# One slab fewer in the ring of weights, one more buffer for modulation tiles

### What does this kernel compute?

```python
c_act = jax.nn.silu(c)
for i in range(DEPTH_2):                                   # 4 blocks
    mod = c_act @ ada_w[i] + ada_b[i]                      # 6 * 1024 numbers
    sh1, sc1, g1, sh2, sc2, g2 = jnp.split(mod, 6, axis=-1)
    h = modulate(rmsnorm(x, mix_norm_g[i]), sh1, sc1)
    y = mixer(h)                    # i = 0, 3: gmlp; 1: mla; 2: hgrn2
    x = x + (1.0 + g1)[:, None, :] * y
    h = modulate(rmsnorm(x, ffn_norm_g[i]), sh2, sc2)
    x = x + (1.0 + g2)[:, None, :] * conv_ffn(h, ff_w_up[i], ff_conv_w[i], ff_conv_b[i], ff_w_down[i])
return rmsnorm(x, final_g)
```

### Which lines change?

The ring of weights has 10 slabs instead of 11, and `adat` has 4 buffers instead of 3. Both take the same SBUF: a slab is 8 x 128 numbers in each partition, a modulation tile is 1024. The program is otherwise the same; all that follows from the two constants moves with them: the slab whose release SP waits for, the place of each slab in the ring and where additions are cut at its end, the tile whose completion POOL waits for, and the number of tiles that POOL issues ahead of its other loads (28 instead of 27, 148 instead of 147, 156 instead of 153 counted from the first).

```diff
 SLAB = 8
-RING = 11
-ADA_RING = 3
+RING = 10
+ADA_RING = 4
 TAIL = HEAD = 2
```

### What does the profiler show before the change?

How to read it: one execution, slowest core, us unless ns; L and a number is a source line. 1 busy time by engine, 2 the same in 40 slices (tenths; PEclk the granted TensorE clock), 3 DMA queues, 4 the chain that set the end, 5 groups by cost and what they waited for, 6 DMA issues and landing times.

```text
span 2424.1 us, 42575 instructions
## 1 busy us (share of the span) xinstructions
PE 2367.2 (98%) x16592; PEld 2069.4 (85%) x16592; DVE 1733.9 (72%) x3598; ACT 546.5 (23%) x1399; POOL 118.0 (5%) x214
## 2 busy tenths in 40 slices
PE   8999999999999999999999999999999999999998
PEld 4477999655669998999999699999789998899998
DVE  5766887447668876668996469967848986666773
ACT  2232010126420102203211332212322212203210
POOL 0000001000000000000110001111001110000000
PEclk9999999999999999999999999999999999999999
DMA  6324557531236566446877158773328875444442
GB/s 247 117 103 144 208 202 266 195 115 36 70 108 252 206 243 212 156 158 218 300 269 247 70 200 297 268 280 138 122 96 306 297 272 202 156 156 141 171 152 87
DMA packets 124340, 453.53 MB, mean 187 GB/s; under 512 B 13952, under 2 KB 16128, under 8 KB 123648
## 3 DMA queue, kind: packets, MB, share of 16 engines
q1 hardware_dynamic: 95136, 339.22, 39.9%
q0 software_dynamic: 29024, 111.75, 13.0%
HBM read 449.87 MB, written 1.05 MB: 186 GB/s over the span
## 4 chain that ended last, share of the span: by engine, by line
PE 84%; DVE 11%; DMA 2%; ACT 2%; issue 2%; DVEq 0%; SPq 0%; ACTq 0%
PE pair L597 54%; PE bank L597 29%; DMA adat<-adaw_dram 2%; DVE adat L2150 1%; DVE att_s L2007 1%; DVE arena L2002 1%; DVE rstd L1779 1%; DVE h L1782 1%; PE bank L880 1%; PE bank L986 0%; DVE arena L2094 0%; DVE arena L1880 0%; DVE arena L1884 0%; ACT h L1401 0%; DVE arena L1882 0%
## 5 line engine op out<-in xcount | busy, mean ns | idle before, releaser
L597 PE MATMUL pair<-h,ring 128*128 128x256 f32 (+1 forms) x2992 | 537.2, 337 | 9.9 <-issue 6.4
L597 PEld LDWEIGHTS pair<-h,ring 128*128 128x128 f32 x2992 | 476.4, 191 | 56.5 <-issue 8.0
L597 PEld LDWEIGHTS bank<-arena 128*128 128x128 f32 (+2 forms) x3064 | 337.2, 185 | 43.1 <-issue 23.7
L597 PE MATMUL bank<-arena 128*128 128x128 f32 (+3 forms) x3064 | 363.8, 280 | 7.9 <-ACT arena L1437 4.9
L597 PE MATMUL pair<-arena 128*128 128x128 f32 (+5 forms) x2986 | 350.9, 282 | 3.0 <-ACT arena L1409 2.1
L597 PE MATMUL pair<-arena,ring 128*128 128x128 f32 (+1 forms) x2400 | 337.5, 297 | 6.3 <-issue 3.8
L597 PEld LDWEIGHTS pair<-arena 128*128 128x128 f32 (+3 forms) x2986 | 316.3, 186 | 31.8 <-issue 22.9
L597 PEld LDWEIGHTS pair<-arena,ring 128*128 128x128 f32 x2400 | 312.3, 192 | 22.8 <-issue 6.1
L2150 DVE CUSTOM_DVE_ANT_0 adat<-adat,crow,cols 128x1024 f32<-128x1024 f32 x192 | 244.2, 1278 | 48.5 <-DMA adat<-adaw_dram 48.3
L597 PE MATMUL pair<-ring,h 128*128 128x512 f32 (+2 forms) x704 | 266.9, 535 | 3.3 <-issue 2.1
L597 PE MATMUL bank<-arena,ring 128*128 128x128 f32 x2028 | 245.7, 277 | 0.1
(11 more groups left out here) (257 smaller groups left out, 2253.6 us busy)
## 6 DMA issues: line engine op xcount, KB each, us to landing
ring<-stream_dram SPq DMA_DIRECT2D x638, 512.0 KB, 4.4
adat<-adaw_dram POOLq DMA_DIRECT2D x192, 512.0 KB, 5.1
arena<-gmrows_dram POOLq DMA_DIRECT2D x2, 2560.0 KB, 11.7
arena<-cmpw_dram POOLq DMA_DIRECT2D x1, 2112.0 KB, 9.8
x<-x_in_dram SPq DMA_DIRECT2D x2, 512.0 KB, 4.6
arena<-mem_in_dram SPq DMA_DIRECT2D x1, 1024.0 KB, 9.1
arena<-gmws_dram POOLq DMA_DIRECT2D x2, 512.0 KB, 13.8
out_dram<-h SPq DMA_DIRECT2D x4, 256.0 KB, 2.3
```

Of the source, the lines that this page charges most:

```text
L597: return nc.tensor.matmul(out, lhsT, rhs, start=start, stop=stop)
```

### How long did it take before?

| | |
|---|---|
| median of three runs | 2427.37 us (2423.33 to 2428.43) |
| the profiled execution's own time | 2426.06 us |
| its span, first to last instruction | 2424.1 us |
| TensorE, VectorE, ScalarE, GpSimd busy | 98%, 72%, 23%, 5% of the span |
| granted TensorE clock, mean | 0.999 |
| slabs, time from issue to landing | 638 of 512 KB, median 4.4 us |
| modulation tiles, time from issue to landing | 192 of 512 KB, median 5.1 us |

### What was predicted before the run?

TensorE, busy 98% of the span, was taken as the bound. Terms of 12.9 + 2.4 - 2.0 = 13.3 us on the profiled 2426.06 us gave 2439.4 us, range 2432 to 2450.

### Faster or slower?

Run time went up by 0.75%.

The changed kernel takes 2443.36 us, the median of four runs (2441.45 to 2444.95), against 2425.35 for the kernel before on the same chip (four runs, 2422.2 to 2428.43): a ratio of 1.0075 [1.0061, 1.0089], or 18.0 us more. The forecast was 2439.4 us, with a range of 2432 to 2450. The profiled execution took 2444.95 us with a span of 2443.2, which is 19.1 us more than the span before.

The account below looks back on a forecast made before the run.

Parts of the forecast that it names:

- Slab 10 late: In five down linears slab 10, issued later, stalls TensorE ahead of pair 1: 12.9 us together; no stall in cdown3.
- Slab 16 one place later: Pair 2 of the down linears: slab 16, second in its burst, costs TensorE 2.4 us in down0 and down1 together.
- The clock: Rival, sharing 0.16 with contention: the granted clock falls behind five down-linear stalls, 8.6 us in all, giving 2448 us.
- cup2: In cup2 the fourth tile buffer shortens the wait behind the gm rows' transfer: 2.0 us back, between 0 and 2.7.
- The other users of the ring: The gm_v linears' later last slab is hidden, 3.4 us without cover; sums cut at the ring's end cost nothing.
- The waits as signs: Expected profile: eleven or twelve ring waits, fewer tile waits, 2 to 3 us stalls in five downs, cup2 2 us shorter.
- The sum: Whole kernel: 12.9 + 2.4 - 2.0 = 13.3 us more, giving 2439.4 us.
- Faster, by giving back the waits for tiles: Rival, 0.04: VectorE's waits for tiles hold the kernel and the added buffer outweighs the slab; 2423.4 us at best.
- Contention: Rival, 0.16 shared with the clock: tiles sent earlier slow the down linears' late slab to 5.9 us, giving 2450 us.

Follow-up runs that it names:

- The slab alone: Changed kernel with modulation tiles back at 3 buffers (10 slabs, 3 buffers): 2446.43 us, ratio 1.0092 to the kernel before.
- the tiles ahead of the sums: Changed kernel (10 slabs, 4 buffers), VectorE doing a pair's modulation tiles before the next pair's four sums, not between them: 2422.27 us, ratio 0.9996.
- the gm rows early: Changed kernel (10 slabs, 4 buffers) with POOL sending gm_v3's rows ahead of cup2's modulation tiles, not among them: 2439.57 us, ratio 1.0063 to the kernel before.
- the tile alone: Changed kernel with 11 slabs again, keeping 4 buffers, room coming from late-loaded hg level masks: 2421.63 us, ratio 0.9988 to the kernel before.
- nine slabs: Changed kernel with one slab fewer still (9 slabs, 4 buffers): 2459.87 us, ratio 1.0148 to the kernel before.
- the gm rows early alone: Kernel before (11 slabs, 3 buffers) with only the gm rows loaded ahead of cup2's tiles: 2422.24 us, ratio 0.9993.

### Why was the prediction right, and where it was wrong?

- **Slab 10 late.** Right in mechanism, place and sign. Forecast 3.3, 3.3, 2.1, 2.1, 2.1 and nothing in cdown3, 12.9 us; measured 2.68, 2.69, 2.98, 1.51, 1.67 and nothing, 11.5. Most of the difference is the landing, for which I took one mean of 3.7: it was 3.24, 3.26, 4.47, 3.28 and 3.17 us. The working with these gives 2.85, 2.87, 2.86, 1.67 and 1.56, each within 0.2 us of the stall. The slab alone and the tiles ahead of the sums show both halves of it.
- **Slab 16 one place later.** The size was near (2.4 forecast, 2.15 waited against 0.42 before, 1.7 more), but the places were wrong. It was 1.24 and 0.40 in cdown1 and cdown2, where I had nothing, and 0.30, 0.21 and 0 in down0, down1 and cdown0. The slab landed 5.3 to 6.7 us after issue and not 4.5; and in the three downs where the clock had fallen, TensorE's own products lasted 1.6 us longer and hid the rest. With the gm rows early, where the clock did not fall in down0, pair 2 waited 1.75 us there and not 0.30.
- **The clock.** This term failed: it stood among the rivals (five falls of 1.7 us, 0.16) and at nothing in the sum; three came in the down linears, 4.9 us. A stall of some 2.7 us in a stream without gaps was priced as the stall alone. The rival named the price rightly. Its half about a slab of 5.9 us did not come true.
- **cup2.** This step failed: -2.0 us forecast, +1.5 measured. I put the gain on the fourth tile being down before the gm rows. But the program sends the rows as a tile's release lets it: 45.5 us after the norm instead of 36.9, and the tile behind them 1.6 us later instead of 4.8. That tile landed after 12.80 us before and after 16.8 now. The buffer's lead went into the longer landing, and VectorE waited 3.51 us in one piece where it had waited at most 2.3. TensorE's stall grew from 1.42 to 2.28 us and brought a slow stretch of 10.62 - 8.93 = 1.7 us; without that stretch cup2 would have been 0.2 us shorter than before. So the plus sign belongs to this execution: in three experiments with four buffers and the rows in their old place (the tile alone, the tiles ahead of the sums, nine slabs) the late tile landed after 15.5 to 16.0 us, no slow stretch came, and cup2 took 151.80, 152.29 and 152.08 us against 152.25 before. The gain of 2.0 us is in none of the four. The kernels with the gm rows early, with three buffers and eleven slabs or with four, take 149.55 or 149.56 us, so what holds this stretch is the rows' place in the queue, not the number of buffers.
- **The other users of the ring.** Right: the stretches of the two gm_v linears are unchanged.
- **The waits as signs.** Right: 11 slab waits, 27.7 us of tile waits, five downs with a stall. Wrong: two of the five stalls were below the 2 to 3 us named, and cup2 was longer, not shorter.
- **The sum.** 13.3 us forecast; 18.0 in the median. By terms, from the traces: pair 1 -1.4, pair 2 -0.7, the clock in the downs +4.9, cup2 +3.5, and the clock's fall that before had and after had not, -1.6; 1.1 in small pieces. That is +5.8 and gives the span's 19.1. The median lay inside the forecast's own 2434 to 2445, which had no clock in it; that is in part luck, as the misses on the low side (pair 1, pair 2 and the fall that did not come, -3.7) took up much of those on the other (the clock and cup2, +8.4), and cup2's came in this execution.
- **Faster, by giving back the waits for tiles.** VectorE's repeated gaps for tiles, 22.4 us of which the tile alone removed, were worth 3.0 us. TensorE's repeated gap is for the slab's sums, and a buffer is not the only remedy for it: the order of tiles and sums closes it with ten slabs. The Trainium skill, "Perfetto Trace Analysis", section "Optimization Strategy", says that a gap that repeats on the engine that should be saturated can point to too few buffers. The trace agrees where it is read for TensorE.
- **Contention.** In cup2 of the changed kernel, SP's slabs were slowed along with POOL's tiles while the gm rows came: the slabs took 9.1 us to land, in the median, against 4.4 over the whole span. The Trainium skill, "DMA: Bandwidth & Descriptors", section "Issuing engines are not separate DMA queues", says that transfers share the DMA engines and interleave whoever started them. The trace agrees, in its DMA issues from 1872 to 1900 (KB, median us to landing):

```profile
ring<-stream_dram SPq DMA_DIRECT2D x8, 512.0 KB, 9.1
adat<-adaw_dram POOLq DMA_DIRECT2D x7, 512.0 KB, 11.0
arena<-gmrows_dram POOLq DMA_DIRECT2D x1, 2560.0 KB, 12.7
```

The downs lost nothing to it that the slab alone did not lose too.

What stays open: which stalls the clock follows. In the change it fell behind stalls of 2.68, 2.69, 2.98 and 2.28 us and not behind 1.51, 1.24 and 1.67. In the slab alone it did not fall behind 2.69 and 2.74 and did behind 3.44; with the gm rows early alone it fell behind 1.93. Over the down linears of all the traces it fell behind each of the nine stalls of 2.81 to 4.96 us and behind none below 1.93; between 1.93 and 2.74 it went both ways. In that middle no size of stall parts the two, and no run here was made to find what does.

### What carries over to other kernels?

A ring has to be as deep as its most demanding consumer needs. If the first use of a unit waits for that unit's last slab, then one place fewer moves that slab behind a release in the middle of the unit before, and what decides is whether landing, plus all that stands between the first sum and the last, fits what the bottleneck still has to do. Take interruptible work out from between the steps of such a chain and put it where the wait will be; that was worth nearly as much here as the slab (1.0075 to 0.9996, against 1.0075 to 0.9988). When a buffer is added for a wait, ask first whether the bottleneck engine feels the wait, and whether one large transfer in the same queue is what makes it.

### What did the runs show of the hardware?

- A stall of 2 to 5 us in a stream of products often cost more than itself, because the granted clock went to the 1.2 GHz level for a time: 88 products took 11.69 us instead of 10.06 in three of five downs of the changed kernel (granted clock 0.85 in down0), and 12.93 at the most, behind a stall of 2.81 us in down1 with the gm rows early (0.77).
- A 512 KB tile sent 1.6 us behind 3 MB in the same queue landed after 16.8 us; slab 10, of the same size, at the head of its burst took 3.2 to 4.5 us.
- That landing differed by 1.3 us between linears of one shape (4.47 in cdown0, 3.17 in cdown2).
